# The adaLN weights fetched and summed in two column halves, rotary angles first, other fetches reordered

## What was changed

`w_ada` is fetched in two halves of 1024 columns: eight blocks of the shift half, then eight of the scale half, 512 KB each, summed and reduced separately (`ada_columns(0)` and `ada_columns(1)`, eight matmuls each). The angles and both sines come ahead of most sums on VectorE and ahead of the squares of x on ScalarE. VectorE waits for `ada_columns(0)` after the fourth sum of the second half. In slot 0 the first projection waits for pairs of rows of `hT` instead of all. GpSimd's queue starts after block 10 of 16, takes q before v, and v only when all sums are done; x blocks 4 and later and `wbd` wait until the q weights have landed; the mask and its cast move back.

```diff
@@ SyncE
-            def ld_ada(kc):
-                sp.dma_start(out=wada_sl[kc], in_=wada_d[kc * 128:(kc + 1) * 128, 0:2 * D]).then_inc(sem("ld_wada%d" % kc), 16)
+            def ld_ada(h, kc):
+                sp.dma_start(out=wada_sl[kc][:, h * D:(h + 1) * D], in_=wada_d[kc * 128:(kc + 1) * 128, h * D:(h + 1) * D]).then_inc(sem("ld_wada%d" % (8 * h + kc)), 16)
...
-            ld_ada(0)
             sp.dma_start(out=posi, in_=pos_d).then_inc(sem("ld_pos"), 16)
-            ld_x(0)
-            sp.dma_start(out=mask32, in_=mask_d).then_inc(sem("ld_mask"), 16)
-            for t in range(1, 4):
-                ld_ada(t)
+            for t in range(4):
+                ld_ada(0, t)
                 ld_x(t)
             for t in range(4, 8):
-                ld_ada(t)
+                ld_ada(0, t)
+            for t in range(8):
+                ld_ada(1, t)
+
+            sp.wait_ge(sem("ld_wq"), 16)
             sp.dma_start(out=wbd.rearrange("p g m -> p (g m)"), in_=wbd_d).then_inc(sem("ld_wbd"), 16)
             for t in range(4, NB):
                 ld_x(t)
+                if t == 7:
+                    sp.dma_start(out=mask32, in_=mask_d).then_inc(sem("ld_mask"), 16)
@@ GpSimd
-            pool.wait_ge(sem("ld_wada4"), 16)
+            pool.wait_ge(sem("ld_wada10"), 16)
             load_x(0, 0)
             load_x(1, 0)
-            pool.wait_ge(sem("ld_wada6"), 16)
+            pool.wait_ge(sem("ld_wada14"), 16)
+            load_w("q")
+
+            pool.wait_ge(sem("v_acc"), 16)
+            for cj in range(4):
+                pool.memset(XA[cj][:, 0:4], 0.0).then_inc(sem("p_xa0"), 1)
             load_w("v")
-            load_w("q")
-            for cj in range(1, 4):
+            load_x(0, 1)
+            load_x(1, 1)
+
+            pool.wait_ge(sem("ld_x1"), 32)
+            for cj in range(2, 4):
                 load_x(0, cj)
                 load_x(1, cj)
-
-            pool.wait_ge(sem("v_acc"), 8)
-            for cj in range(4):
-                pool.memset(XA[cj][:, 0:4], 0.0).then_inc(sem("p_xa0"), 1)
@@ TensorE
-            def ada_columns():
-                pe.wait_ge(sem("v_acc"), 8)
+            def ada_columns(h):
+                pe.wait_ge(sem("v_acc"), 8 * h + 8)
                 pe.wait_ge(sem("p_const"), 3)
-                for i in range(16):
-                    ins = pe.matmul(bank(5, i, i + 1), lhsT=acc[:, i * 128:(i + 1) * 128], rhs=ones32[:, 0:1], start=True, stop=True)
+                for i in range(8):
+                    ins = pe.matmul(bank(4 + h, i, i + 1), lhsT=acc[:, h * D + i * 128:h * D + (i + 1) * 128], rhs=ones32[:, 0:1], start=True, stop=True)
                 ins.then_inc(sem("t_modc"), 1)
@@ in_proj(g, s)
-                if cj == 0:
+                if cj == 0 and s > 0:
                     modulated(tc)
                 o = turn(PROJI[s, g])
                 for kc in range(8):
+                    if s == 0 and g == 0 and kc % 2 == 0:
+                        pe.wait_ge(sem("v_hT" if kc % 4 else "a_hT"), 2 * (kc // 4) + 2)
                     ins = pe.matmul(o, lhsT=WX[g][:, cj, kc, :], rhs=hT[:, kc, tc * 512:(tc + 1) * 512], start=(kc == 0), stop=(kc == 7))
@@ gates(s)
+                if s == 0:
+                    pe.wait_ge(sem("ld_wbd"), 16)
@@ TensorE, the prologue
             for p in range(4):
                 x_transpose(0, p)
-            ada_columns()
-            pe.wait_ge(sem("ld_wbd"), 16)
+            ada_columns(0)
+            ada_columns(1)
@@ ScalarE
-            x_square(0, range(4))
-            x_rstd(0)
             act.wait_ge(sem("v_ang"), 9)
             act.activation(out=SN, in_=ANG, func=AF.Sin).then_inc(sem("a_sin"), 1)
-            act.wait_ge(sem("v_g1"), 3)
-            hT_even(0, (0, 2))
             act.wait_ge(sem("v_ang"), 14)
             act.wait_ge(sem("v_trig"), 2)
             act.activation(out=SN, in_=ANG, func=AF.Sin).then_inc(sem("a_sin"), 1)
+            x_square(0, range(4))
+            x_rstd(0)
+            act.wait_ge(sem("v_g1"), 3)
+            hT_even(0, (0, 2))
@@ VectorE
-            dve.wait_ge(sem("ld_mask"), 16)
-            dve.tensor_copy(out=maskT, in_=mask32).then_inc(sem("v_const"), 1)
...
-            def ada_sum(kc):
-                dve.wait_ge(sem("ld_wada%d" % kc), 16)
+            def ada_sum(h, kc):
+                a = acc[:, h * D:(h + 1) * D]
+                w = wada_sl[kc][:, h * D:(h + 1) * D]
+                dve.wait_ge(sem("ld_wada%d" % (8 * h + kc)), 16)
...
-            for kc in range(3):
-                ada_sum(kc)
-            ada_sum(3)
-            x_norm(0)
-            for kc in range(4, 8):
-                ada_sum(kc)
...
             wrap(5)
-            dve.wait_ge(sem("t_modc"), 1)
-            dve.tensor_tensor(out=smc(SM_SHIFT, 8), in0=bank(5, 0, 8), in1=ppc(PP_BSH, 8), op=ALU.add).then_inc(sem("v_g1"), 1)
...
+            ada_sum(0, 0)
+            ada_sum(0, 1)
             dve.wait_ge(sem("a_sin"), 1)
             dve.tensor_scalar(out=sinS3[:, :, 0:32], in0=sin3, scalar1=-1.0, scalar2=None, op0=ALU.mult).then_inc(sem("v_trig"), 1)
             dve.tensor_copy(out=sinS3[:, :, 32:64], in_=sin3).then_inc(sem("v_trig"), 1)
             dve.tensor_scalar(out=ANG, in0=ANG, scalar1=PI / 2, scalar2=None, op0=ALU.add).then_inc(ang, 1)
             wrap(10)
+            for kc in range(2, 6):
+                ada_sum(0, kc)
             dve.wait_ge(sem("a_sin"), 2)
             dve.tensor_copy(out=cosF, in_=SN).then_inc(sem("v_trig"), 1)
-
+            for kc in range(6, 8):
+                ada_sum(0, kc)
+            x_norm(0)
+            for kc in range(8):
+                ada_sum(1, kc)
+                if kc == 3:
+                    dve.wait_ge(sem("t_modc"), 1)
+                    dve.tensor_tensor(out=smc(SM_SHIFT, 8), in0=bank(4, 0, 8), in1=ppc(PP_BSH, 8), op=ALU.add).then_inc(sem("v_g1"), 1)
+            dve.wait_ge(sem("t_modc"), 2)
+            dve.scalar_tensor_tensor(out=smc(SM_G1, 8), in0=bank(5, 0, 8), scalar=1.0, in1=ppc(PP_BSC, 8), op0=ALU.add, op1=ALU.add).then_inc(sem("v_g1"), 1)
...
+            hT_odd(0, (1, 3))
...
                 if s in XN_SLOT:
                     x_norm(XN_SLOT[s])
+                if s == 2:
+                    dve.wait_ge(sem("ld_mask"), 16)
+                    dve.tensor_copy(out=maskT, in_=mask32).then_inc(sem("v_const"), 1)
```

More of the change, by code:

```diff
@@ L959, in x_norm @@
                     dve.tensor_scalar(out=xn[b], in0=xs[b], scalar1=smc(SM_RSTD + 4 * tc + b), scalar2=None, op0=ALU.mult).then_inc(sem("v_xn"), 1)
-            def ada_sum(kc):
-                dve.wait_ge(sem("ld_wada%d" % kc), 16)
+            def ada_sum(h, kc):
+                a = acc[:, h * D:(h + 1) * D]
+                w = wada_sl[kc][:, h * D:(h + 1) * D]
+                dve.wait_ge(sem("ld_wada%d" % (8 * h + kc)), 16)
                 if kc == 0:
                     dve.wait_ge(sem("a_sc"), 1)
-                    dve.tensor_scalar(out=acc, in0=wada_sl[0], scalar1=smc(SM_SC), scalar2=None, op0=ALU.mult).then_inc(sem("v_acc"), 1)
+                    dve.tensor_scalar(out=a, in0=w, scalar1=smc(SM_SC), scalar2=None, op0=ALU.mult).then_inc(sem("v_acc"), 1)
                 else:
-                    dve.wait_ge(sem("v_acc"), kc)
-                    dve.scalar_tensor_tensor(out=acc, in0=wada_sl[kc], scalar=smc(SM_SC + kc), in1=acc, op0=ALU.mult, op1=ALU.add).then_inc(sem("v_acc"), 1)
+                    dve.wait_ge(sem("v_acc"), 8 * h + kc)
+                    dve.scalar_tensor_tensor(out=a, in0=w, scalar=smc(SM_SC + kc), in1=a, op0=ALU.mult, op1=ALU.add).then_inc(sem("v_acc"), 1)
             def hT_odd(tc, ps_):
@@ L1025, in _ @@
             wrap(10)
+            for kc in range(2, 6):
+                ada_sum(0, kc)
             dve.wait_ge(sem("a_sin"), 2)
             dve.tensor_copy(out=cosF, in_=SN).then_inc(sem("v_trig"), 1)
+            for kc in range(6, 8):
[8 more added lines that the diff above has]
+            dve.scalar_tensor_tensor(out=smc(SM_G1, 8), in0=bank(5, 0, 8), scalar=1.0, in1=ppc(PP_BSC, 8), op0=ALU.add, op1=ALU.add).then_inc(sem("v_g1"), 1)
+            dve.wait_ge(sem("v_g1"), 2)
+            dve.tensor_tensor(out=smc(SM_G1, 8), in0=smc(SM_G1, 8), in1=ppc(PP_NPRE, 8), op=ALU.mult).then_inc(sem("v_g1"), 1)
+            dve.wait_ge(sem("v_g1"), 3)
+            hT_odd(0, (1, 3))
             def conv(s):
```

## What the kernel has to compute

```python
mod = jnp.einsum('bd,de->be', jax.nn.silu(c), w_ada[l]) + b_ada[l]      # w_ada is 1024 x 3072
shift, scale, gate = jnp.split(mod, 3, axis=-1)
h = rms_norm(x, norm_pre[l]) * (1.0 + scale[:, None, :]) + shift[:, None, :]
proj = jnp.einsum('bsd,de->bse', h, w_in[l])
xa, ga, q, k, v, gb = jnp.split(proj, SPLIT_IDX, axis=-1)
xa = causal_depthwise_conv(xa, conv_w[l], conv_b[l])
ya = rg_lru(xa, ...) * jax.nn.silu(ga)
ya = rms_norm(ya, norm_rec[l])
# q and k rotated by cos and sin of positions * inv_freq
outs, lses = zip(*[dilated_attention(qh, kh, vh, w, d) for (w, d) in DILATED_PATTERNS])
wts = jax.nn.softmax(jnp.stack(lses, axis=0), axis=0)
att = jnp.einsum('pbhs,pbhsd->bhsd', wts, jnp.stack(outs, axis=0))
yb = rms_norm(att * jax.nn.silu(gb), norm_att[l])
mix = jnp.einsum('bse,ed->bsd', jnp.concatenate([ya, yb], axis=-1), w_out[l])
x = x + gate[:, None, :] * rms_norm(mix, norm_post[l])
```

## Where the time went without the edit

| what | value |
|---|---|
| time, median of three runs | 535.96 us |
| the profiled execution, its own time | 528.65 us |
| its span on the slowest core (core 7) | 527.1 us |
| spans of the 8 cores | 524.3 to 527.1 us |
| granted TensorE clock, mean, by core | 0.910 to 0.929 |
| busy PE, VectorE, ScalarE, GpSimd | 77%, 66%, 66%, 19% of the span |
| chain that ended last | PE 41%, ACT 19%, DVE 17%, issue 12%, DMA 6% |
| HBM read, written | 52.10 MB, 10.49 MB |

### Profiler output for the unedited kernel

The page is one execution under the profiler, slowest core; times in us unless marked ns, Lnnn a source line. Parts: engine busy times, 40 slices in busy tenths (PEclk is TensorE's granted clock), DMA queues, the critical chain, the costliest instruction groups (busy, mean ns, idle before and its releaser), DMA issues.

```text
span 527.1 us, 11637 instructions; the slowest of 8 cores (524.3 to 527.1 us)
## 1 busy us (share of the span) xinstructions
PE 408.3 (77%) x4244; PEld 220.2 (42%) x4244; DVE 348.7 (66%) x491; ACT 347.9 (66%) x508; POOL 97.8 (19%) x92
## 2 busy tenths in 40 slices
PE   0025889788597968799898768679999999399993
PEld 0025344333243423344343225556777767034441
DVE  1577657478568788998898447867778786224432
ACT  3202399889788975878769877767878876133331
POOL 1040000000000100000000000232544344136665
PEclk9999999979889997999998786689999999699997
DMA  8999960230200670220700072190000002119996
GB/s 239 338 305 209 208 165 27 71 90 1 81 1 26 134 121 2 80 70 17 196 1 2 0 242 79 20 143 2 4 4 3 4 2 51 73 42 309 279 287 241
DMA packets 15640, 54.95 MB, mean 104 GB/s; under 512 B 1632, under 2 KB 3808, under 8 KB 13920
## 3 DMA queue, kind: packets, MB, share of 16 engines
q1 hardware_dynamic: 12816, 45.81, 28.0%
q0 software_dynamic: 2768, 8.39, 10.1%
HBM read 52.10 MB, written 10.49 MB: 119 GB/s over the span
## 4 chain that ended last, share of the span: by engine, by line
PE 41%; ACT 19%; DVE 17%; issue 12%; DMA 6%; POOL 2%; SPq 2%; DVEq 1%; POOLq 1%; ACTq 0%
PE ps L686 10%; PE ps L651 9%; PE ps L619 6%; DMA big<-w_ada 6%; PE ps L527 5%; PE ps L508 5%; DVE big L1063 3%; PE ps L522 2%; ACT L770 2%; DVE big L1093 2%; ACT big L880 2%; DVE big L1095 2%; ACT big L770 2%; DVE big L1059 2%; ACT big L771 1%
## 5 line engine op out<-in xcount | busy, mean ns | idle before, releaser
L527 PE MATMUL ps<-big 128*128 128x512 bf16 x384 | 91.6, 389 | 9.3 <-DVE big L1095 9.3
L880 ACT ACTIVATE big<-ps 128x1024 bf16<-128x1024 f32 x76 | 75.4, 1018 | 14.2 <-PE ps L619 13.5
L1157 DVE TENSOR_TENSOR big<-big 128x1024 bf16<-128x1024 bf16 x76 | 66.8, 908 | 25.7 <-ACT big L880 24.5
L651 PE MATMUL ps<-big 128*64 128x32 bf16 (+2 forms) x1784 | 73.5, 245 | 1.5 <-issue 1.0
L508 PE MATMUL ps<-big 128*128 128x512 bf16 x256 | 65.2, 411 | 9.8 <-DVE big L1095 5.4
L619 PE MATMUL ps<-big 64*128 64x32 bf16 (+1 forms) x984 | 51.9, 252 | 15.1 <-ACT big L880 10.3
L686 PE MATMUL ps<-big 128*128 128x512 bf16 x256 | 58.0, 387 | 5.8 <-DVE big L1178 4.5
L527 PEld LDWEIGHTS ps<-big 128*128 128x128 bf16 x384 | 37.1, 99 | 54.6 <-issue 16.1
L651 PEld LDWEIGHTS ps<-big 128*64 128x64 bf16 x1784 | 53.0, 124 | 13.2 <-issue 9.7
L426 POOL COPY big<-big 128x3 f32<-128x3 f32 x16 | 3.4, 210 | 246.6 <-DVE big L1041 246.6
L619 PEld LDWEIGHTS ps<-big 64*128 64x128 bf16 x984 | 35.5, 136 | 32.2 <-issue 31.6
(11 more groups left out here) (112 smaller groups left out, 626.9 us busy)
## 6 DMA issues: line engine op xcount, KB each, us to landing
big<-x SPq DMA_DIRECT2D x32, 512.0 KB, 7.1
big<-w_ada SPq DMA_DIRECT2D x8, 1024.0 KB, 18.6
out<-big SPq DMA_DIRECT2D x16, 512.0 KB, 4.6
big<-w_att POOLq DMA_DIRECT2D x4, 1024.0 KB, 14.1
big<-w_ada SPq DMA_DIRECT2D x8, 512.0 KB, 4.3
big<-vscr SPq DMA_DIRECT2D x2, 2048.0 KB, 10.1
big<-w_lru POOLq DMA_DIRECT2D x8, 256.0 KB, 28.0
vscr<-big SPq DMA_DIRECT2D x1, 2048.0 KB, 12.4
```

The source lines that it names most:

```text
L527: ins = pe.matmul(o, lhsT=hT[:, kc, i * 128:(i + 1) * 128], rhs=W_[:, kc, :], start=(kc == 0), stop=(kc == 7))
L651: ins = pe.matmul(of, lhsT=lh, rhs=rh, start=fresh[what, a], stop=False, skip_group_check=True)
L880: act.activation(out=Pt[pt], in_=view(ps[:, sb_ * 512:sb_ * 512 + 1], [[512, 2], [1, 512]]), func=AF.Exp, scale=0.125).then_inc(sem("a_e"), 1)
L1157: dve.tensor_tensor(out=pv, in0=pv, in1=mview, op=ALU.mult).then_inc(sem("v_p"), 1)
```

## Expected

The prologue, which nothing overlaps, was taken to bound the start, with VectorE its new limit. 3.2 us gained at hT, about 4.2 us with the earlier first projection, nearly all reaching the end: 531.8 us, range 528.5 to 535.0.

## On the chip

Slower: a run takes 0.83% more time than it did.

The changed kernel takes 534.75 us (median of 12 executions, 529.63 to 546.14), and the kernel before, timed with it, 533.35 us (12 executions). The ratio is 1.0083, with a 95% interval of 1.0046 to 1.0119: 0.8% slower. The forecast was 531.8 us against 535.96, which is 0.8% faster. The three executions behind the 535.96 that the forecast started from all belong to the upper group; of the other nine of the kernel before six are at 528.1 to 531.2 us.

The account below looks back on a forecast made before the run.

Parts of the forecast that it names:

- the limit of the prologue: Prologue: VectorE becomes the limit, waits some 2.5 us for the shift, sums end at 43.4; ScalarE starts hT at 47.9.
- the 4.2 forecast: Prologue into slot 0: 3.2 us gained at hT, about 4.2 in all, first projection ending near 53.2 instead of 57.3.
- The step that failed: Fetches before chunk 1: x blocks 4 to 7 start at about 45, land near 63; nearly all gain reaches the end.
- the last block of w_ada land by 38: Prologue fetch: last w_ada block lands by about 38, its DMA wait before ended at 40.20, as weight and x transfers come later.
- The way to slower that the forecast named: Chunk 1 waits for v weights and x blocks 4 to 7, 6 us late: 538 us; slower by over 0.2% given 0.08.

## Afterwards

### Why the prediction was wrong

The forecast was 531.8 us, 0.8% faster; the change made the kernel 0.8% slower (ratio 1.0083, interval 1.0046 to 1.0119). Two things did that. The fetches take back nearly the whole gain of the prologue before slot 2, which leaves the changed kernel level with the one before instead of 0.8% faster. And most executions of the changed kernel have cores on which TensorE's granted clock is 0.81 of full speed for 161 us, which makes the slowest core 5 to 7 us later: without such a core it took 529.62 us against 529.90, with one 535.33. The measured 534.75 us lies inside the stated range of 528.5 to 535.0, but by luck: the range was laid around a gain, from a base of 535.96 that is itself of the upper of the two groups of times.

**The prologue was right.** The forecast had VectorE as the limit of the prologue, with a wait of some 2.5 us for the first half of the columns, the last sum done at 43.4, the evacuation at 47.9 and the end of the first projection at 53.2. The trace has a wait of 2.31 us, the last sum done at 42.5 and the evacuation at 46.99. ScalarE reads the finished first projection at 52.30 where it did so at 57.82. The median core starts slot 0 at 48.6 us instead of 54.8 and slot 1 at 62.4 instead of 68.3: about 6 us gained, more than the 4.2 forecast.

**The step that failed** is the one on the fetches: "x blocks 4 to 7 start at about 45 and land near 63, just in time for chunk 1. So nearly all the gain should reach the end." They wait until the q weights have landed, which was at 47.8 us and not 45, so they were issued at 47 to 51 us, and block 7 lands at 65.9, as late as before (65.6), where they had been issued at 28 to 31. Before, ScalarE came to it late anyhow, at 67.65, after it had begun on the four blocks at 64.53. In the changed kernel ScalarE is free at 58.7 and waits for them (its squares begin at 61.67, 64.05 and, for block 7, 66.31); VectorE normalises chunk 1 at 69.43 instead of 70.76, and TensorE, idle for 6.19 us, transposes it at 72.43 instead of 73.75. So 6 us of gain become 1.3 us there, and the median core starts slot 2 at 84.2 instead of 85.0 and ends at 526.2 instead of 526.4 (cores without the 0.81 stretch). What the forecast had wrong is the landing itself and not the moment at which chunk 1 needs it: in this trace 3.1 us lie between the square of block 7 and the normalisation, so a landing at 63 would have put the normalisation near 66.1, 4.6 us before the 70.76 of before, enough for the 4.2 us forecast (an estimate from these rows).

**The blocks are late because all fetches of chunks 0 and 1 together fill the DMA engines.** The engines' share up to 66 us is 0.97 to 0.98 in the kernel before and 0.94 to 0.97 in the changed one, and between 40 and 66 us both write 5.45 MB at 209 and 210 GB/s. The last of what chunks 0 and 1 need (w_ada, eight blocks of x, q, v, `wbd`, the first recurrence weights) lands at 64 to 67 us in every order tried. Four runs show it. With x no longer held back for q, block 7 still landed at 65.8 and v came at 59.0 instead of 55.0, so that slot 1 slipped from 62.4 to 68.2. With all other fetches in their old order block 7 landed at 65.6 and TensorE waited 5.15 us for q. With x ahead of q, block 7 landed at 47.4, but v at 64.2, and the kernel took 534.23 us. With most of x blocks 4 to 7 left out, the changed kernel took 526.87 us against 530.71 for the kernel before with the same cut: 3.8 us faster, with slot 2 4.4 us earlier and the median core's end 5.1 us earlier, while the cut gave the kernel before nothing (ratio 1.0006). So later slots hand nothing back; the gain is stopped by the fetches. By the Trainium skill's page "DMA: Bandwidth & Descriptors", section "Issuing engines are not separate DMA queues", transfers started from SyncE and GpSimd run on the same 16 DMA engines and interleave. This case agrees: the two queues' shares between 40 and 66 us went from 76.9% and 26.0% to 68.0% and 31.6%, and the bytes written stayed at 5.45 MB.

Two things go beyond a fixed amount of data. By the bytes read the changed kernel moved less between 40 and 66 us, 8.1 MB against 8.8, and it issued four of its eight recurrence loads only at 63 to 67 us, where the kernel before had all of them queued near 41; that block 7 lands no earlier for it goes with this slower flow, whose cause was not looked for. And the landing isn't the whole loss: behind its idle stretch TensorE's granted clock is at 0.5 until 76.5 us. In one pair of executions in which block 7 landed at 65.3 and 65.2 us, slot 2 started at 83.9 in the changed kernel and at 81.9 with slot 1 held until that landing, where the clock stayed at 1.00 from 72 to 85 us instead of 0.78 to 0.90. So some 2 us of the lost gain are the price of the idle stretch in clock, by that pair alone.

The forecast also had the last block of w_ada land by 38 because the others moved away from it. It landed at 40.1, against 40.7. That cost nothing, since VectorE was the limit, but it was the same sign: the engines were full already.

**The second cause was not in the forecast at all**, and it is what turns level into slower. With the gain lost, the changed kernel should have been level with the kernel before. In executions in which no core had a mean granted clock of 0.886 or less it is: 529.62 us (3 executions) against 529.90 (44 executions). But it had such cores in 24 of 27 executions, which took 535.33 us in the median, and the kernel before in 13 of 57 (19 of these 57 are from a chip on which the changed kernel was not run, and none of the 19 has such a core). Of the twelve executions of the kernel before that were timed with the change and have no clock on record, six are over 535 us, against eleven of the changed kernel's twelve with such cores. The two profiled ones show a granted clock of 0.81 from 207 to 368 us, on cores 2 and 3 and on cores 4 and 5, and these reach the attention near 315 us instead of 309 and end 5 to 7 us after the others. The time is that of the slowest core, so one pair is enough. It is not the chip alone: on one chip, side by side, 5 of 5 executions of the changed kernel had it and 1 of 7 of the kernel before; on another, 8 of 10 and 12 of 31. With x no longer held for q, or with the fetches in their old order, it was 3 of 10 each, and with x ahead of q 1 of 10. The guess that TensorE's early run through slots 0 and 1 sets it off fell: with slot 1 held to 66 us it was still in 4 of 5 executions beside the changed kernel. On yet another chip that variant had none in 10, and the kernel before none in 19. What in the change makes it so frequent is open; the order of the fetches in it is involved, since the three runs that let x go without waiting for q had it rarely (7 of 30, beside 8 of 10 of the changed kernel on the same chip), but how that reaches 207 us was not shown.

The Trainium skill's page "TensorE: Matmul & The Clock Gate" (Part 1, on the peak-current limiter) tells of such a third state, 13/16 of the clock, which takes a whole die once three of its cores run dense matmuls, and holds while the load lasts. The level agrees, 0.8125 in the records. The rest does not: in both traces cores 2 and 3 had it and cores 0 and 1 of the same die did not, and 44 of 57 executions of the kernel before, with matmuls on all eight cores, had no core with such a low mean clock.

The way to slower that the forecast named, x blocks 4 to 7 and v 6 us late with 538 us, had the right place and the wrong picture: block 7 came 0.3 us later than before, too late only for an earlier start.

### What to carry to other kernels

- Where the DMA engines are full from the start until the work reaches a steady state, a shorter computation in front gains nothing beyond that point. Add up the bytes that the first stages need, divide by the measured rate (here 311 to 341 GB/s of source bytes; a load that casts to bf16 counts with its f32 size), and compare the end with the moment at which each stage will now ask for its data, not with the moment of before.
- A landing that cost nothing in the old schedule (65.6 us, used at 67.65) is late in one that is 6 us shorter: move every consumer's time along with the gain, and ask of each landing that has to move along what would make it earlier.
- Idle time of TensorE can cost twice, as the wait and, as here, as the lower clock behind it: look at the granted clock after the wait too.
- When times of one kernel form two groups, look at the granted clock core by core before explaining a difference by the code. Here it decides the sign of a change that is level otherwise.

### What the runs showed of the hardware

- In the kernel before, the rate falls from 341 GB/s (core 7, 13 to 28 us, SyncE's plain loads alone; 330 to 341 on the eight cores) to 209 GB/s (core 3, 40 to 66 us, with GpSimd's casting loads beside them), but only because the casting loads are counted by what they write. Counted by what they read it is 337 GB/s, the same. In the changed kernel it is 347 and 311 GB/s on core 3. The queues share the engines unevenly: GpSimd's had 76.9% of their time in that stretch of the kernel before. A 32 KB block of x issued near 50 us landed at 61.7, behind 512 KB of `wbd` that took until 59.0.
- TensorE's granted clock has a third level, 0.81. It came at 207 us and went at 367 to 368 us on all eight cores that showed it in two profiled executions, cores 2 to 5 in both. A stretch of 161 us in it, partly at 0.5 as on the other cores, cost 5 to 7 us.
- Behind an idle stretch of 6.19 us TensorE's granted clock was at 0.5 from 69.6 to 76.5 us; 16 transposes took 1.87 us in it and 1.05 us at 1.00.
